# Query norm as scalars on the scores, and memory and latent heads in one row with two in flight

**Trace summary.** How to read it: one execution, slowest core, us unless ns; L and a number is a source line. 1 busy time by engine, 2 the same in 40 slices (tenths; PEclk the granted TensorE clock), 3 DMA queues, 4 the chain that set the end, 5 groups by cost and what they waited for, 6 DMA issues and landing times.

```text
span 3349.9 us, 52214 instructions
## 1 busy us (share of the span) xinstructions
PE 3240.5 (97%) x20284; PEld 2917.6 (87%) x20284; DVE 1999.6 (60%) x2041; ACT 1652.3 (49%) x1958; POOL 1291.4 (39%) x523
## 2 busy tenths in 40 slices
PE   7999999999799999999999999999999999999998
PEld 7998999998569989888999999897888888888886
DVE  4544644644434466171544472445998998998997
ACT  4333334332124335540433455413777777777775
POOL 6764687881018855340688773230000000000000
PEclk9999999999789999999999999999999999999999
DMA  5443454543225433344445443245988988988995
GB/s 220 168 151 139 165 186 152 187 176 138 76 76 183 181 139 139 126 151 141 174 177 187 154 160 140 108 157 199 372 337 341 372 338 338 372 339 339 371 340 202
DMA packets 96649, 704.23 MB, mean 210 GB/s; under 512 B 10736, under 2 KB 10736, under 8 KB 10896
## 3 DMA queue, kind: packets, MB, share of 16 engines
q1 hardware_dynamic: 96336, 701.31, 56.3%
q10 hardware_dynamic: 144, 1.05, 0.1%
q0 software_dynamic: 48, 0.13, 0.0%
HBM read 701.40 MB, written 1.05 MB: 210 GB/s over the span
## 4 chain that ended last, share of the span: by engine, by line
PE 86%; DVE 5%; issue 4%; POOL 3%; ACT 2%; DMA 0%; DVEq 0%; POOLq 0%; ACTq 0%
PE bank L611 21%; PE bank L612 21%; PE bank L613 21%; PE bank L722 8%; POOL half_lo L573 3%; DVE kept L2216 2%; PE bank L1013 2%; PE bank L719 1%; PE bank L1153 1%; PE bank L816 1%; PE bank L687 1%; PE bank L838 1%; PE bank L1199 1%; PE bank L1171 1%; PE bank L736 1%
## 5 line engine op out<-in xcount | busy, mean ns | idle before, releaser
L573 POOL TENSOR_TENSOR half_lo<-ring,half_hi 128x1024 fp32r<-128x1024 f32 x518 | 1290.5, 2498 | 917.6 <-ACT half_hi L1283 913.5
L1283 ACT ACTIVATE half_hi<-ring 128x1024 fp32r<-128x1024 f32 x518 | 544.6, 1057 | 763.1 <-PE bank L613 666.0
L611 PE MATMUL bank<-h_hi,half_hi 128*128 128x256 f32 x2928 | 839.2, 287 | 16.1 <-POOL half_lo L573 8.4
L612 PE MATMUL bank<-h_lo,half_hi 128*128 128x256 f32 x2928 | 831.0, 284 | 0.0
L613 PE MATMUL bank<-h_hi,half_lo 128*128 128x256 f32 x2928 | 830.8, 284 | 0.0
L611 PEld LDWEIGHTS bank<-h_hi,half_hi 128*128 128x128 f32 x2928 | 564.4, 193 | 23.5 <-issue 6.6
L612 PEld LDWEIGHTS bank<-h_lo,half_hi 128*128 128x128 f32 x2928 | 564.5, 193 | 0.7
L613 PEld LDWEIGHTS bank<-h_hi,half_lo 128*128 128x128 f32 x2928 | 564.4, 193 | 0.0
L1691 ACT ACTIVATE expert_parts<-ring 128x1024 fp32r<-128x1024 f32 x336 | 337.2, 1055 | 113.3 <-PE bank L613 113.3
L1691 ACT ACTIVATE expert_parts<-kept 128x1024 fp32r<-128x1024 f32 x336 | 337.1, 1054 | 83.8 <-PE bank L613 82.1
L611 PE MATMUL bank<-expert_parts,h_hi 128*128 128x512 f32 x896 | 359.3, 401 | 3.5 <-DVE expert_parts L2363 2.0
(11 more groups left out here) (332 smaller groups left out, 5004.0 us busy)
## 6 DMA issues: line engine op xcount, KB each, us to landing
ring<-stream SPq DMA_DIRECT2D x327, 1024.0 KB, 4.8
kept<-experts SPq DMA_DIRECT2D x168, 1024.0 KB, 7.0
ring<-experts SPq DMA_DIRECT2D x168, 1024.0 KB, 6.6
con<-consts SPq DMA_DIRECT2D x1, 1505.0 KB, 8.5
kept<-x_in SPq DMA_DIRECT2D x1, 1024.0 KB, 5.0
kept<-mem SPq DMA_DIRECT2D x1, 1024.0 KB, 16.5
lent<-mem SPq DMA_DIRECT2D x1, 1024.0 KB, 18.5
lent<-mem ACTq DMA_DIRECT2D x1, 1024.0 KB, 8.0
```

What stands on the lines that cost most here:

```text
L573: nc.gpsimd.tensor_tensor(half_lo[:, h % HALVES, :], ring[:, u % RING, s * HALF:(s + 1) * HALF], half_hi[:, h % HALVES, :].bitcast(F32), A ...
L611: mm(dst, w_hi, x_hi, start=start, stop=False, skip_group_check=shared)
L612: mm(dst, w_hi, x_lo, start=False, stop=False, skip_group_check=shared)
L1283: nc.scalar.activation(half_hi[:, h % HALVES, :], ring[:, u % RING, s * HALF:(s + 1) * HALF], ACT.Copy).then_inc(hi_ready, 1)
```

**Old kernel.**

| | before |
|---|---|
| median of three runs | 3351.86 us |
| the profiled execution | 3351.75 us |
| its span | 3349.9 us |
| mean granted clock of TensorE | 0.984 |
| busy: TensorE / VectorE / ScalarE / GpSimd | 3240.5 / 1999.6 / 1652.3 / 1291.4 us |
| chain that ended last, share of TensorE | 86% |

**Reference program.**

```python
def memory_attention(q_mem, mem, mem_norm_g, w_mem_kv, g_q, g_k):
    ...
    scores = jnp.einsum('bqhd,bmhd->bhqm', q, k).astype(jnp.float32) * (MEM_HEAD_DIM ** -0.5)
    p = jax.nn.softmax(scores, axis=-1).astype(v.dtype)
    o = jnp.einsum('bhqm,bmhd->bqhd', p, v)

def mla_queries(h, w_in, g_q_lora, w_uq, g_q_nope, g_q_rope, cos, sin):
    ...
    q = (rms_norm(c_q, g_q_lora) @ w_uq).reshape(b, s, MLA_HEADS, QK_HEAD_DIM)
    q_nope = rms_norm(q[..., :QK_NOPE_DIM], g_q_nope)
    q_rope = apply_rope(rms_norm(q[..., QK_NOPE_DIM:], g_q_rope), cos[:, :, None, :], sin[:, :, None, :])
    return q_nope, q_rope, q_mem

def causal_mla_attention(q_nope, q_rope, k_nope, k_rope, v):
    ...
        scores = (jnp.einsum('bqhd,bkhd->bhqk', qn, k_nope[:, :end])
                  + jnp.einsum('bqhd,bkd->bhqk', qr, k_rope[:, :end])).astype(jnp.float32) * scale
        mask = (start + jnp.arange(Q_BLOCK))[:, None] >= jnp.arange(end)[None, :]
        scores = jnp.where(mask, scores, -jnp.inf)
        p = jax.nn.softmax(scores, axis=-1).astype(v.dtype)
        outs.append(jnp.einsum('bhqk,bkhd->bqhd', p, v[:, :end]))
```

**Change tried.** The query's gain is multiplied in as the projection is read out of PSUM, and its square is taken from the same banks. The squares are summed with the token on the partition (18 narrow products), so that the norm is a scalar per token and head, `q_scale`, which is multiplied into the scores. For this, scores of the two parts go to separate banks. The three rotation products are issued together into three places. Memory and latent heads are one row of ten, with two sets of score and probability buffers; scores of head h + 2 are issued before the values of head h. Unit 5 of `kv0` moves to the start of the second block.

```diff
-    runs = [("kv", 0, 8) if l else ("kv", 6, 2), ("mu", 0, 4), ("xq", 0, 4), ("ax", 0, 4), ("gx", 0, 4), ("wv", 0, 1), ("ay", 0, 1),
+    runs = [("kv", 0, 8) if l else ("kv", 5, 3), ("mu", 0, 4), ("xq", 0, 4), ("ax", 0, 4), ("gx", 0, 4), ("wv", 0, 1), ("ay", 0, 1),
...
-                    ("kv0", 1, 1), ("uq", 0, 1), ("kv0", 2, 1), ("uq", 1, 1), ("kv0", 3, 3)]
+                    ("kv0", 1, 1), ("uq", 0, 1), ("kv0", 2, 1), ("uq", 1, 1), ("kv0", 3, 2)]
...
+        small_odd = sb("small_odd", [PARTS, 6])
+        q_scale = sb("q_scale", [PARTS, 4 * MLA_HEADS])
...
+        flight = ((at_s, at_p, small), (sg[:, 0, :], sg[:, 1, :], small_odd))
...
-            norm(MLA_HEADS, 1, ones)
-            norm(3, 1, C("blocks"))
+
+            pe.wait_ge(q_squared, 5)
+            wait(pe, rs_ready, t.now("rs"))
+            for h in range(MLA_HEADS):
+                for m in range(TT):
+                    mm(bank[3][:, 2 * h + m:2 * h + m + 1], SQ[:, h, m * PARTS:(m + 1) * PARTS], ones[:, 0:1], start=True, stop=True)
+            per_tile = bank[3][:, 2 * MLA_HEADS:4 * MLA_HEADS].rearrange("p (i h m) -> p i m h", i=3, m=TT)
+            halves = C("blocks").rearrange("p (b c) -> p b c", b=2)[:, :, 0]
+            for i, tile in enumerate((SQ[:, 6, :], SQ[:, 7, :], sq_sum[:, :])):
+                for m in range(TT):
+                    last = mm(per_tile[:, i, m, :], tile[:, m * PARTS:(m + 1) * PARTS], halves, start=True, stop=True)
+            last.then_inc(q_summed, 1)
+
+            def scores(h):
+
+                n = t.add("score", 1)
+                wait(pe, s_ready, n - 2)
+                if h < MEM_HEADS:
+                    pieces = [(bank[4 + n % 2], MEM_HALF(mem_q, h), MEM_HALF(mem_k, h))]
+                else:
+                    i = h - MEM_HEADS
+                    pieces = [(bank[4 + n % 2], q_nope[:, i, :], k_nope[:, i, :]),
+                              (bank[n % 2], MEM_HALF(q_rot, i), k_rot[64 * (i % 2):64 * (i % 2) + 64, 0, :])]
+                for b, a, c in pieces:
+                    for q in range(TT):
+                        last = mm(b[:, q * TOK:(q + 1) * TOK], a[:, q * PARTS:(q + 1) * PARTS], c, start=True, stop=True)
+                last.then_inc(sc_done, 1)
+
+            def turn(h):
+
+                n = t.add("head", 1)
+                pe.wait_ge(p_ready, n)
+                wait(pe, pt_ready, n - 1)
+                probs = flight[h % 2][1]
+                for q in range(TT):
+                    for m in range(TT):
+                        last = nc.tensor.transpose(bank[6][:, m * TOK + q * PARTS:m * TOK + (q + 1) * PARTS],
+                                                   probs[:, q * TOK + m * PARTS:q * TOK + (m + 1) * PARTS], C("ident"))
+                last.then_inc(pt_done, 1)
+
+            def values(h):
+
+                pe.wait_ge(pt_ready, t.now("head"))
+                wait(pe, y_ready, t.now("y"))
+                if h < MEM_HEADS:
+                    rows_, value = slice(64 * (h % 2), 64 * (h % 2) + 64), lambda m: mem_v[:, m, h * MEM_HD:(h + 1) * MEM_HD]
+                else:
+                    i = h - MEM_HEADS
+                    rows_, value = slice(0, PARTS), lambda m: v_mla[:, m, i * VHD:(i + 1) * VHD]
+                for m in range(TT):
+                    last = mm(bank[7][rows_, 0:TOK], value(m), at_t[:, m * TOK:(m + 1) * TOK], start=m == 0, stop=m == TT - 1)
+                last.then_inc(o_done, 1)
+                t.add("y", 1)
 
             pe.wait_ge(quad_read, t.now("quad"))
             pe.wait_ge(normed, mem_k_normed)
-            mem_attention(None, lambda h: project(mem2, kv[5:6] if h == 0 else [], token_major=True),
-                          lambda: project(mem2, kv[4:5], token_major=True))
-            wait_normed()
-            rope(q_rope, 3)
-
+            scores(0)
+            scores(1)
+            for i in range(3):
+                last = mm((bank[6][:, 0:TOK], bank[6][:, TOK:2 * TOK], bank[7][:, 0:TOK])[i], C("rot"), q_rope[:, i, :],
+                          start=True, stop=True)
+                if i:
+                    last.then_inc(rope_done, 1)
+            t.add("rope", 2)
+            project(mem2, kv[4:5], token_major=True)
             pe.wait_ge(rope_read, t.now("rope"))
-            attention(MLA_HEADS,
-                      lambda h: [(q_nope[:, h, :], k_nope[:, h, :]), (MEM_HALF(q_rot, h), k_rot[64 * (h % 2):64 * (h % 2) + 64, 0, :])],
-                      lambda h, j, m: v_mla[:, m, h * VHD:(h + 1) * VHD], 1, VHD)
+            for b in range(2):
+                wait_last_read(pe, kv[4] + 1, b)
+            for h in range(MEM_HEADS + MLA_HEADS):
+                turn(h)
+                if h + 2 < MEM_HEADS + MLA_HEADS:
+                    scores(h + 2)
+                values(h)
             pe.wait_ge(y_ready, t.now("y"))
             project(Y_mla, AT["out1"])
...
-                    project(mem2, U["kv"][6:7], token_major=True)
+                    project(mem2, U["kv"][5:7], token_major=True)
...
-            for j in range(1, 4):
-                read_out(kv, j, xk, ACT.Copy)
-            act.wait_ge(quad_read, t.add("quad", 2))
-            squares(q_nope, MLA_HEADS)
-            roots(MLA_HEADS, 1, NOPE)
-            squares(q_rope, 3)
-            roots(3, 1, ROPE, sg_flat, 0, guard=False)
-            attention(MEM_HEADS, lambda h: value_out(kv, 1) if h == 0 else None, lambda: value_out(kv, 0))
-            attention(MLA_HEADS)
+            read_out(kv, 1, xk, ACT.Copy)
+            act.wait_ge(unit_done, AT["uq"][0] + 1)
+            for b, n in ((0, 2), (1, 2), (2, 1)):
+                nc.scalar.activation(SQ[:, 2 * b:2 * b + n, :], two(bank[4 + b])[:, 0:n, :], ACT.Square).then_inc(q_squared, 1)
+            read_out(kv, 2, xk, ACT.Copy)
+            act.wait_ge(unit_done, AT["uq"][1] + 1)
+            nc.scalar.activation(SQ[:, 5:7, :], two(bank[4]), ACT.Square).then_inc(q_squared, 1)
+            nc.scalar.activation(SQ[:, 7, :], bank[5][:, 0:TOK], ACT.Square)
+            nc.scalar.activation(sq_sum[:, :], bank[5][:, TOK:2 * TOK], ACT.Square).then_inc(q_squared, 1)
+            t.add("quad", 2)
+            read_out(kv, 3, xk, ACT.Copy)
+            act.wait_ge(q_summed, 1)
+            for i, dim in ((0, NOPE), (1, ROPE)):
+                cols = slice(2 * MLA_HEADS * i, 2 * MLA_HEADS * (i + 1))
+                last = nc.scalar.activation(q_scale[:, cols], bank[3][:, cols], ACT.Sqrt, bias=C("eps"), scale=1.0 / dim)
+            last.then_inc(q_root, 1)
+
+            def exps(h):
+
+                raw, probs, stat = flight[h % 2]
+                act.wait_ge(s_ready, t.add("exp", 1))
+                for q in range(TT):
+                    last = nc.scalar.activation(probs[:, q * TOK:(q + 1) * TOK], raw[:, q * TOK:(q + 1) * TOK], ACT.Exp,
+                                                bias=stat[:, q:q + 1], accum_out=stat[:, 2 + q:3 + q])
+                last.then_inc(e_ready, 1)
+
+            exps(0)
+            exps(1)
+            value_out(kv, 0)
+            for h in range(MEM_HEADS + MLA_HEADS):
+                n = t.add("head", 1)
+                act.wait_ge(pt_done, n)
+                wait(act, o_done, n - 1)
+                nc.scalar.activation(at_t[:, :], bank[6][:, :], ACT.Copy).then_inc(pt_ready, 1)
+                if h + 2 < MEM_HEADS + MLA_HEADS:
+                    exps(h + 2)
             t.add("x", 1)
             opening_by_units(gain("norm_g", 5), AT["ffn11"][0])
...
+                    value_out(U["kv"], 1)
...
-            dve.wait_ge(unit_done, AT["uq"][0] + 1)
             for m in range(5):
-                last = v.tensor_copy(q_nope[:, m, :], bank[4 + m // 2][:, (m % 2) * TOK:(m % 2 + 1) * TOK])
+                dve.wait_ge(q_squared, m // 2 + 1)
+                last = v.tensor_scalar(q_nope[:, m, :], bank[4 + m // 2][:, (m % 2) * TOK:(m % 2 + 1) * TOK],
+                                       P("g_q_nope"), None, ALU.mult)
             last.then_inc(quad_read, 1)
-            dve.wait_ge(unit_done, AT["uq"][1] + 1)
             for m in range(4):
-                dst = q_nope[:, 5, :] if m == 0 else q_rope[:, m - 1, :]
-                last = v.tensor_copy(dst, bank[4 + m // 2][:, (m % 2) * TOK:(m % 2 + 1) * TOK])
+                dve.wait_ge(q_squared, 4 + m // 2)
+                dst, g = (q_nope[:, 5, :], "g_q_nope") if m == 0 else (q_rope[:, m - 1, :], "g_q_rope")
+                last = v.tensor_scalar(dst, bank[4 + m // 2][:, (m % 2) * TOK:(m % 2 + 1) * TOK], P(g), None, ALU.mult)
             last.then_inc(quad_read, 1)
-
-            def norm_piece(src, j, n, g, r, end):
-
-                dve.wait_ge(rs_ready, t.add("rs", 1))
-                did(v.reciprocal(r[:, j * TOK:(j + n) * TOK], r[:, j * TOK:(j + n) * TOK]))
-                for k in range(j, j + n):
-                    last = v.scalar_tensor_tensor(src[:, k, :], src[:, k, :], g, r[:, k * TOK:(k + 1) * TOK], ALU.mult, ALU.mult)
-                if end:
```

(76 more changed lines are left out.)

**Forecast.** Bound by a serial hand-over between engines and TensorE's clock: 5 + 4 + 7 + 1 + 37 is 54 us, 59 with low clock. 103.2 - 59 - 7.1 saves 37 us, giving 3315 us, between 3303 and 3333.

**After the run.** The kernel now needs 1.1% less time.

| | before | after |
|---|---|---|
| median | 3353.25 us (4 runs, 3351.82 to 3356.30) | 3315.20 us (4 runs, 3313.91 to 3318.28) |
| ratio, 95% interval | | 0.9885 (0.9874 to 0.9897) |
| the profiled execution, its span | 3351.75, 3349.9 us | 3318.28, 3316.5 us |
| mean granted clock | 0.984 | 0.990 |
| busy: TensorE / VectorE / ScalarE | 3240.5 / 1999.6 / 1652.3 us | 3222.5 / 1987.3 / 1649.4 us |

The kernel is 38.05 us faster by the medians.

A forecast was written before the change was run, and what follows sets the result against it.

The forecast's parts named there:

- The step that failed: In a latent head, the second head in flight hides a wait of some 0.7 us for copied probabilities, leaving about 4.0 us.
- VectorE might set the pace: In the heads, VectorE's two score passes, reduction and weighing are nearly as long as TensorE's turn; either may set the pace.
- narrow sums: In the new stretch, the norm's sums as 18 narrow products were to take 5 us.
- first two scores and the rotations: In the new stretch, two scores and three rotations were to take 4 us.
- the unit between: The kv unit left in the new stretch, ahead of the row of heads, was to take 7 us.
- start of the row: In the new stretch, starting the row of ten heads was to take 1 us.
- the ten heads: In the new stretch, 37 us: six with latent scores at 4.1 us, four at about 3 us.
- the allowance: Five us added to the new stretch's 54 us for parts of it at the low clock, making 59.
- The moved unit: At the second block's start, the kv unit sent there was to be fully paid, at 7.07 us.
- The way to a slower kernel: Low clock for the whole row, heads handed over singly at some 8 us: stretch and unit 113 us, kernel 3362; slower, 0.02.

**Why the prediction was right.**

The forecast was 3315 us, from 59 us for the stretch between the last key unit and the output projection, 103.2 before; measured were 3315.2 us and 58.3 us. One step of it failed all the same, and other terms made up for it.

**The main cause.** Before, the query norm ran as a chain through three engines (TensorE, ScalarE, VectorE) with full-width tiles, and TensorE stood and waited in it. With the norm left out, the otherwise unchanged kernel went from 3354.5 to 3329.4 us. The chain cost 17.6 us by itself: with TensorE at full clock in both, the part up to the first rotation took 47.0 us with the norm and 29.5 with it left out. Second comes the clock. TensorE ran at 1.2 GHz in much of the stretch (a granted clock of 0.72 on average) because of its waits; with products that nothing reads put into them, the otherwise unchanged kernel went from 3354.5 to 3339.7 us, the stretch from 103.2 to 87.9 us and the clock to 0.97. With the norm as 18 narrow products and a scalar per token the wait chain is gone, and most of the low clock with it. The two figures are not shares of the 38 us: the narrow products cost 4.0 us themselves, and both kernels have to hold the same units to be compared. With the moved unit put back, the stretch took 63.0 us at a clock of 0.95, 40.2 less than before. An estimate from these runs: 15.3 of them are the clock, 17.6 - 4.0 = 13.6 the norm, and the other 11.3 come from the rest of the change, the rotations issued together, the new order of the products and the second head in flight, which were not all parted.

**The second head in flight** was a smaller part. With one head in flight and all else of the change kept, the kernel took 3322.3 us, a ratio of 0.9905 to before in place of 0.9885, and the stretch 65.7 us in place of 58.3. Of these 7.4 us 6.7 lie in the memory heads, which ran at half clock then (5.7 us each, against 3.2), so that what was lost was mostly clock. No run shows whether a single head in flight always brings the low clock there.

**The step that failed** is that the second head in flight hides the wait for the copied probabilities in a latent head, so that one takes about 4.1 us instead of 4.71. One takes 4.40 us, and the wait is longer than the 0.69 us of before. This is one such head in the timeline of the kernel after:

```profile
901.19 1.13 PE L1009 MATMUL bank<-at_t,lent 128*128 128x256 f32 x4 [0.91 <-ACT at_t L1631]
...
901.42 0.87 DVE L2276 SCALAR_TENSOR_TENSOR hid<-bank,q_scale,con 128x256 f32<-128x256 f32 x2
...
902.16 0.60 PE L995 MATMUL bank<-con,sg 128*128 128x128 f32 x4
...
902.33 0.88 DVE L2281 SCALAR_TENSOR_TENSOR hid<-bank,q_scale,hid 128x256 f32<-128x256 f32 x2
...
903.24 0.69 DVE L2283 TENSOR_REDUCE small<-hid 128x2 f32<-128x512 f32 x1
...
903.96 0.51 ACT L1620 ACTIVATE hid<-hid,small 128x256 f32<-128x256 f32 x1 [2.82 <-DVE small L2283]
...
904.96 0.57 ACT L1631 ACTIVATE at_t<-bank 128x512 f32<-128x512 f32 x1
905.09 0.17 DVE L2289 RECIPROCAL small<-small 128x2 f32<-128x2 f32 x1 [0.83 <-ACT hid L1620]
905.29 0.61 DVE L2291 TENSOR_SCALAR hid<-hid,small 128x256 f32<-128x256 f32 x2
...
905.59 1.13 PE L1009 MATMUL bank<-at_t,lent 128*128 128x256 f32 x4 [0.90 <-ACT at_t L1631]
...
905.82 0.87 DVE L2276 SCALAR_TENSOR_TENSOR sg<-bank,q_scale,con 128x256 f32<-128x256 f32 x2
```

The copy to `at_t` could go at 902.8, when the turn is done, but stands behind the exponentials of the next head in ScalarE's order, and those wait for VectorE's two score passes and the reduction; VectorE in turn waits 0.83 us for the exponentials before it weighs. The loop score, reduction, exponential, weighing closes on itself in 4.40 us (901.42 to 905.82), and TensorE follows. That VectorE might set the pace had been named; that its loop runs through ScalarE, and takes the copy along, had not. What a latent head gained on the 4.71 us of before came almost wholly from elsewhere: it takes 4.45 us with one head in flight too. Before, its four score products alternated between 128 and 64 rows, and all but the first pair began 0.63 us apart. In the new order (two of each kind in a row, in banks of their own) those of 128 rows begin 0.48 us apart (two take 0.96 us, 908.11 to 909.07), those of 64 rows 0.53, and the four take about 2.0 us instead of 2.4 (951.67 to 954.08). First before, then with one head in flight:

```profile
951.67 0.59 PE L816 MATMUL bank<-kept,lent 128*128 128x256 f32 x2
952.20 0.70 PE L816 MATMUL bank<-kept 64*128 64x256 f32 x2
...
953.46 0.70 PE L816 MATMUL bank<-kept 64*128 64x256 f32 x2
954.08 0.65 PE L827 MATMUL bank<-con,hid 128*128 128x128 f32 x4
```

```profile
908.11 1.03 PE L984 MATMUL bank<-kept,lent 128*128 128x256 f32 x4
909.07 1.13 PE L984 MATMUL bank<-kept 64*128 64x256 f32 x4
```

The Trainium skill states in "TensorEngine Tiling (Array Packing)", "Key Properties", that changing the tiling mode drains TensorE. That fits the 0.63 us against 0.48 and 0.53, but no run here parts the order of the products from their banks.

**The other terms**, forecast and measured: narrow sums 5 and 4.0 us; first two scores and the rotations 4 and 4.7; the unit between 7 and 7.9; start of the row 1 and 0.7; the ten heads 37 and 40.9, of which the heads at full clock are 38.6 (the run with the moved unit put back, which had the clock at 1.00 throughout its row); 5 us had been set aside for low clock. The row was forecast too short by 1.6 us at full clock; the narrow sums, 1.0 us shorter than forecast, and the allowance covered it. So the sum of the stretch came out by terms that made up for each other. That the time came out within 0.2 us is luck: the medians are known to some 4 us, and the low clock cost another 1.6 us behind the stretch, which no term held.

**The moved unit**, one `kv` unit of the second block that used to run among the first block's memory heads, was to cost its full 7.07 us at the start of the second block. It cost 6.9 there, and with it back in the first block the kernel took 3314.5 us, no different. In the first block it lengthened the part ahead of the heads by 7.0 us. It had been filling for a wait that the change took away, so it costs its length in either place.

**The way to a slower kernel**, a low clock through the whole row with heads handed over one by one at 8 us, did not come. Not even the run with one head in flight came near it, as its latent heads had a clock of 0.98.

**What to carry to other kernels.**

Where TensorE waits in a serial chain, count the wait twice: once as it is, and once as the clock that it takes from the products behind it, which here was 15 us of 103 and could be had back alone by filling the waits. A norm along the products' contracted side can be a scalar per token on the result, as here, which turns full-width sums, roots and reciprocals into narrow ones. A second item in flight brings only what the slowest loop through the engines allows (here 4.40 us a head): follow the loop through every engine's order of issue before crediting the wait as hidden.

**What was not expected of the hardware.**

A stretch without any idle time can end at half clock. TensorE is busy throughout the narrow sums, as two windows of the kernel after show (window, its length, busy time of TensorE's products, its weight loads, VectorE, ScalarE and GpSimd, granted clock, DMA share and rate):

```profile
857.89:861.90 4.01, 4.01 (x38) 3.99 (x36) 0.00 (x0) 0.60 (x1) 0.00 (x0) 0.95 0.76 249
861.90:863.91 2.01, 2.01 (x10) 1.20 (x9) 0.48 (x2) 1.72 (x3) 0.00 (x0) 0.50 0.06 24
```

TensorE was at 1.2 GHz when the scores began and for the rotations after them (0.50 up to 866.63), with no wait in between. What stood ahead was 18 products of one or two columns. Two more kernels with these sums, the one with one head in flight and the one with the unit put back, were at 0.50 behind them as well; the kernel before with its waits filled and the one without the norm, which have none, were at 1.00 up to their first rotation. The transfers are not the difference: at 250 GB/s the kernel without the norm held 1.00 from 857.96 to 861.90. That the narrow products are the cause was not tested by itself.

Products on different halves of the rows overlap. In the kernel with one head in flight the first memory head's two products of 64 rows are followed by a rotation 2.00 us after their start:

```profile
861.31 2.07 PE L984 MATMUL bank<-lent 64*128 64x256 f32 x4
...
863.31 2.93 PE L1017 MATMUL bank<-kept,con 128*128 128x256 f32 x6
```

After, the first two heads' four products, on rows 0 to 63 and 64 to 127, take 2.01 us to the first rotation (861.90 to 863.91): twice the products in the same time, at a clock of 0.50 in both. The Trainium skill says in the same "Key Properties" of "TensorEngine Tiling (Array Packing)" that different tiles can load weights and multiply in parallel. This trace agrees, with four products in 2.01 us against two in 2.00.
